# Head scales moved into the softmax, a rotation moved to GpSimd, and a reordered third mixer, in a one-core diffusion backbone

### What does this kernel compute?

```python
q = rms_norm(q.reshape(b, n, n_heads, HEAD_DIM), q_norm)
k = rms_norm(k.reshape(b, n, n_kv, HEAD_DIM), k_norm)
...
q, k = apply_rope(q, ang_hd), apply_rope(k, ang_hd)
...
s = jnp.einsum('bqhgd,bkhd->bhgqk', qi, k).astype(jnp.float32) * scale
...
p = jax.nn.softmax(s, axis=-1)[..., :n_keys].astype(v.dtype)
return jnp.einsum('bhgqk,bkhd->bqhgd', p, v)
```

### What was edited?

In A and B the queries are no longer scaled by their head's norm: they are rotated in place in `raw`, turned from there, and the scale goes into the row maximum and the exponential. GpSimd makes two products of the rotation and the context's gain. On even batches VectorE divides the last probabilities before it looks for the next maximum, now in every mixer. ScalarE copies turned queries and keys ahead of the exponentials wherever no projection fills the batch, so in D too. In C the turns of queries and keys wait for different things, the values' matmuls of context tokens (`"c"`) are put between them, and the third group's tiles alternate between two PSUM banks. The diff, cut:

```diff
@@ -138,7 +138,9 @@
 def proj_bank(kind, g, t):
-    return (t, B_P - t if kind == "C" else (B_P, B_O, B_WARM)[t % 3], B_P)[min(g, 2)]
+    if kind == "C" and g == 2:
+        return (B_P, B_O)[t % 2]
+    return (t, (B_PT[1], B_O, B_PT[0], B_P)[t] if kind == "C" else (B_P, B_O, B_WARM)[t % 3], B_P)[min(g, 2)]
 def per_pair(kind):
...
@@ -487,7 +497,7 @@
                 else:
                     v["raw"] = [part(f"raw{i}", [P, TT, QKV_W]) for i in range(4)]
                     v["nrm"] = part("nrm", [P, TT, nh * HD])
-                    v["qn"] = part("qn", [P, TT, (HPG[kind] + 2) * HD])
+                    v["qn"] = part("qn", [P, TT, 2 * HD if kind in "AB" else 4 * HD])
                     v["g"] = part("g", [P, nh * HD])
                     v["qt"] = rbc[:, 0:N_TOK].unsqueeze(1)
                     v["kt"] = part("kt", [P, 1, N_TOK])
...
@@ -516,13 +527,16 @@
         def head_scales(kind, g):
-            hrs = tiles[kind]["hrs"]
-            return hrs[g % len(hrs)][:, 0:TT * 2].rearrange("p (t h) -> p t h", h=2)
+            hrs, nh = tiles[kind]["hrs"], HPG[kind] + (KVPG[kind] if kind != "C" else 0)
+            return hrs[g % len(hrs)][:, 0:TT * nh].rearrange("p (t h) -> p t h", h=nh)
         def query_scale(kind, p, i, t):
-            return head_scales(kind, p)[:, t, i:i + 1] if kind == "C" else scale_of[kind]
+            if kind == "D":
+                return scale_of[kind]
+            h = 2 * (p % per_pair(kind)) + i
+            return head_scales(kind, p // per_pair(kind))[:, t, h:h + 1]
         def turned_out(kind, p):
@@ -685,6 +699,21 @@
                                                    ap=[[1, GRID_W], [RPB_W, 6], [1, GRID_W]])
                                            ).then_inc(bias_in[g % 2], 16)
+                def rotate(g):
+
+
+                    raw = v["raw"][g % 4][:, :, 0:(HPG[kind] + KVPG[kind]) * HD]
+                    pair = "p t (e two) -> p t e two"
+                    pool.wait_ge(mixer_in, n_loads[kind])
+                    pool.wait_ge(gains_made.sem, gains_made.after(s))
+                    pool.wait_ge(raw_ready.sem, raw_ready.after((s, g), TT - 1))
+                    for e in range(2):
+                        pool.tensor_tensor(v["rope"].rearrange(pair, two=2)[:, :, :, e],
+                                           raw[:, 1:TT].rearrange(pair, two=2)[:, :, :, 1 - e],
+                                           v["sg"].rearrange(pair, two=2)[:, :, :, e], ALU.mult)
+                    pool.wait_ge(rsq_ready.sem, rsq_ready.after((s, g)))
+                    pool.tensor_tensor(raw[:, 0, :], raw[:, 0, :], v["g"][:], ALU.mult).then_inc(rope_ready.sem, 1)
+
                 if kind == "D":
                     load_bias(0)
                     load_bias(1)
@@ -702,6 +731,8 @@
                     if kind == "C" and g == 0:
                         at = 2 * TT
                         power(v["hrs"][0][:, 0:at], v["hms"][:, 0:at], c_q_ms_ready, "q ms", c_q_rs_ready)
+                    if kind in "AB":
+                        rotate(g)
                     power(v["hrs"][g % len(v["hrs"])][:, at:nh], v["hms"][:, at:nh], hms_ready, (s, g), hrs_ready)
                     if kind == "C":
                         if g == 0:
...
@@ -844,7 +875,7 @@
                 if g >= 2 and k0 == 0:
                     n = raw_ready.at[(s, g)] + t
-                    pe.wait_ge(raw_ready.sem, n)
+                    pe.wait_ge(raw_ready.sem, n - 1 if kind == "C" and g == 2 and t else n)
                 project(s, g, t, range(k0, k1))
             def first_projection(s):
@@ -859,20 +890,25 @@
                             pe.wait_ge(h_ready.sem, h_ready.after(s, 2 * k + t))
                         project(s, 0, t, (k,))
-            def turn_qk(s, p):
+            def turn_qk(s, p, types):
                 kind = stage_kind(s)
                 v = tiles[kind]
                 g = p // per_pair(kind)
-                pe.wait_ge(qn_ready.sem, qn_ready.after((s, g)))
-                if kind == "C":
+                if kind != "C":
+                    pe.wait_ge(qn_ready.sem, qn_ready.after((s, g)))
+                elif "q" in types:
+                    pe.wait_ge(c_rotated.sem, c_rotated.after((s, g)))
+                    if p == 0:
+                        pe.wait_ge(raw_ready.sem, raw_ready.after((s, 1), 2))
+                else:
+                    pe.wait_ge(qn_ready.sem, qn_ready.after((s, g)))
                     pe.wait_ge(kr_scaled.sem, kr_scaled.after((s, g)))
-                if p == 0 and kind == "C":
-
-                    pe.wait_ge(raw_ready.sem, raw_ready.after((s, 1), proj_tiles(kind) - 1))
                 if p >= 2:
                     pe.wait_ge(pt_ready.sem, pt_ready.after((s, p - 2, 1), 1))
                 for i, (what, n, w) in enumerate(qkt_types(kind, p)):
+                    if what not in types:
+                        continue
                     bank = B_PT[i % 2]
                     if i >= 2:
                         pe.wait_ge(qkt_ready.sem, qkt_ready.after((s, p), i - 2))
@@ -881,9 +917,10 @@
                             src = v["qn"][:, t, 2 + n, :] if what == "k" else v["qraw"][g % 2][:, t, n, :]
                             mm = pe.transpose(ps[0:w, bank, t * P:(t + 1) * P], src, ident[:])
                     else:
-                        at = (p % per_pair(kind)) * P if what == "q" else HPG[kind] * HD
+                        at = (p % per_pair(kind)) * P if what == "q" else 0 if kind in "AB" else HPG[kind] * HD
+                        src = v["raw"][g % 4] if what == "q" and kind in "AB" else v["qn"]
                         for t in range(TT):
-                            mm = pe.transpose(ps[:, bank, t * P:(t + 1) * P], v["qn"][:, t, at:at + P], ident[:])
+                            mm = pe.transpose(ps[:, bank, t * P:(t + 1) * P], src[:, t, at:at + P], ident[:])
                     mm.then_inc(qkt_made.sem, 1)
             def scores(s, b):
@@ -937,7 +974,9 @@
                                           tiles[kind]["p"][b % 3][:, i, n * P:(n + 1) * P], ident[:])
                     mm.then_inc(pt_made.sem, 1)
-            def values(s, b):
+            def values(s, b, tiles_of):
+
+
                 kind = stage_kind(s)
                 v = tiles[kind]
@@ -963,14 +1002,17 @@
                 def turned(i, col):
                     return v["pt"][2 * (b % 2) + i][:, col:col + P]
-                if x == 0:
+                if b == 0 and kind == "C":
+                    pe.wait_ge(raw_ready.sem, raw_ready.after((s, 2), proj_tiles(kind) - 1))
+                if x == 0 and "c" in tiles_of:
                     for i in range(2):
-                        pe.matmul(out(i, 0), val(0, i), turned(i, 0), start=True, stop=True)
-                for n in range(3):
+                        mm = pe.matmul(out(i, 0), val(0, i), turned(i, 0), start=True, stop=True)
+                for n in range(3 if "l" in tiles_of else 0):
                     for i in range(2):
                         mm = pe.matmul(out(i, lat), val(n + 1, i), turned(i, at + n * P),
                                        start=(n == 0), stop=(n == 2))
-                mm.then_inc(o_made.sem, 1)
+                if x == 1 or tiles_of != "l":
+                    mm.then_inc(o_made.sem, 1)
             def output(s, m, p):
@@ -1133,7 +1175,11 @@
                     for t in range(TT - 1):
                         projection(s, 1, t)
                     projection(s, 1, TT - 1, 0, KD - 2)
-                turn_qk(s, 0)
+                if kind == "C":
+                    turn_qk(s, 0, "q")
+                    turn_qk(s, 0, "k")
+                else:
+                    turn_qk(s, 0, "qk")
                 if kind != "C":
                     projection(s, 1, TT - 1, KD - 2, KD)
                 pe.wait_ge(mixer_in, n_loads[kind])
@@ -1148,10 +1194,19 @@
                     for piece in fills(kind, b):
                         if not piece[-1]:
                             projection(s, *piece)
-                    if b >= 3:
-                        values(s, b - 3)
-                    if b % 2 == 1 and b + 1 < BATCHES:
-                        turn_qk(s, (b + 1) // 2)
+                    turn = b % 2 == 1 and b + 1 < BATCHES
+                    if turn and kind == "C":
+                        if b >= 3:
+                            values(s, b - 3, "l")
+                        turn_qk(s, (b + 1) // 2, "q")
+                        if b >= 3:
+                            values(s, b - 3, "c")
+                        turn_qk(s, (b + 1) // 2, "k")
+                    else:
+                        if b >= 3:
+                            values(s, b - 3, "cl")
+                        if turn:
+                            turn_qk(s, (b + 1) // 2, "qk")
                     for piece in fills(kind, b):
                         if piece[-1]:
                             projection(s, *piece)
@@ -1269,8 +1324,7 @@
```

(79 more changed lines are left out.)

### What does the profiler show before the change?

How to read it: one execution, slowest core, us unless ns; L and a number is a source line. 1 busy time by engine, 2 the same in 40 slices (tenths; PEclk the granted TensorE clock), 3 DMA queues, 4 the chain that set the end, 5 groups by cost and what they waited for, 6 DMA issues and landing times.

```text
span 2951.1 us, 44365 instructions
## 1 busy us (share of the span) xinstructions
PE 2904.3 (98%) x17591; PEld 2811.0 (95%) x17591; DVE 2278.3 (77%) x3487; ACT 1253.2 (42%) x2001; POOL 133.6 (5%) x143
## 2 busy tenths in 40 slices
PE   8999999999999999999999999999999999999999
PEld 6999879999999988999999987899999999989999
DVE  5889887888787877888888876678888887767653
ACT  3332464443333256443333348644333334554432
POOL 0000110000000010000000012000000001310000
PEclk9999999999999999999999999999999999999999
DMA  7656304555555512455555531255555555324332
GB/s 284 209 211 217 142 32 171 185 209 199 183 191 187 215 58 93 182 192 210 190 186 193 213 104 41 72 199 192 198 199 184 190 220 177 108 67 178 128 140 95
DMA packets 87721, 490.21 MB, mean 166 GB/s; under 512 B 11824, under 2 KB 13168, under 8 KB 51376
## 3 DMA queue, kind: packets, MB, share of 16 engines
q1 hardware_dynamic: 83696, 480.42, 44.3%
q0 software_dynamic: 3904, 8.24, 1.1%
HBM read 485.33 MB, written 3.29 MB: 166 GB/s over the span
## 4 chain that ended last, share of the span: by engine, by line
PE 62%; issue 29%; DVE 5%; ACT 2%; DMA 1%; POOL 0%; SPq 0%; DVEq 0%; POOLq 0%; ACTq 0%
PE ps L792 20%; PE ps L797 10%; PE ps L811 9%; PE ps L832 6%; PE ps L995 4%; PE ps L815 4%; PE ps L776 2%; DVE F_junk L1531 1%; PE ps L936 1%; PE ps L971 1%; DMA boot<-in_mod_w 1%; PE ps L1069 1%; DVE w_lo L1511 1%; PE ps L917 1%; PE ps L921 1%
## 5 line engine op out<-in xcount | busy, mean ns | idle before, releaser
L792 PE MATMUL ps<-h_hi,w_hi 128*128 128x386 f32 x2688 | 908.1, 338 | 0.0
L792 PE MATMUL ps<-h_lo,w_hi 128*128 128x386 f32 x2688 | 893.3, 332 | 0.0
L1511 DVE TENSOR_TENSOR w_lo<-w_raw,w_hi 128x2048 fp32r<-128x2048 f32 (+3 forms) x282 | 706.2, 2504 | 33.6 <-ACT w_hi L1183 33.3
L1531 DVE CUSTOM_DVE_ANT_0 F_junk<-F_slab,cond,mod_b 128x1024 f32<-128x1024 f32 x544 | 706.4, 1298 | 13.1 <-DVE mod L1531 0.5
L1183 ACT ACTIVATE w_hi<-w_raw 128x2048 fp32r<-128x2048 f32 (+4 forms) x278 | 578.7, 2082 | 15.1 <-DMA w_raw<-in_ffn_dn 11.2
L792 PEld LDWEIGHTS ps<-h_lo,w_hi 128*128 128x128 f32 x2688 | 512.5, 191 | 0.0
L792 PEld LDWEIGHTS ps<-h_hi,w_hi 128*128 128x128 f32 x2688 | 503.0, 187 | 0.0
L797 PE MATMUL ps<-h_hi,w_lo 128*128 128x386 f32 x2688 | 494.3, 335 | 0.0
L811 PE MATMUL ps<-F_act_hi,w_hi 128*128 128x384 f32 x1408 | 473.6, 336 | 0.0
L811 PE MATMUL ps<-F_act_lo,w_hi 128*128 128x384 f32 x1408 | 473.3, 336 | 0.0
L797 PEld LDWEIGHTS ps<-h_hi,w_lo 128*128 128x128 f32 x2688 | 468.9, 187 | 0.0
(11 more groups left out here) (363 smaller groups left out, 3321.3 us busy)
## 6 DMA issues: line engine op xcount, KB each, us to landing
w_raw<-in_ffn_gu SPq DMA_DIRECT2D x176, 1024.0 KB, 4.8
F_slab<-in_mod_w SPq DMA_DIRECT2D x272, 512.0 KB, 5.6
w_raw<-in_ffn_dn SPq DMA_DIRECT2D x64, 1408.0 KB, 6.5
w_raw<-in_d_w SPq DMA_DIRECT2D x8, 1536.0 KB, 6.6
boot<-in_mod_w SPq DMA_DIRECT2D x8, 1024.0 KB, 10.6
w_raw<-in_a_w SPq DMA_DIRECT2D x4, 1536.0 KB, 6.4
w_raw<-in_b_w SPq DMA_DIRECT2D x4, 1536.0 KB, 6.4
w_raw<-in_c_w SPq DMA_DIRECT2D x8, 544.0 KB, 3.7
```

What stands on the lines that cost most here:

```text
L792: pe.matmul(ps[:, 2 * par + u, 0:N_MOVE], w[0][:, k, u, :], h[:, k, :], start=(k == 0 and h is h_hi), stop=False)
L1511: dve.tensor_tensor(w_lo[par][:, 0:w], w_raw[par][:, 0:w], w_hi[par][:, 0:w], ALU.subtract).then_inc(w_split_lo.sem, 1)
L1531: dve.tensor_tensor_reduce(out=junk[:], in0=w, in1=cond[:, c, :], scale=scale, scalar=mod_b[:, n:n + 1], op0=ALU.mult, op1=ALU.add, accum_ ...
```

### How fast was the old version?

| | before |
|---|---|
| time, median of 3 | 2951.76 us |
| profiled execution: its time | 2952.97 us |
| its span | 2951.1 us |
| TensorE matmul busy | 2904.3 us (98%) |
| VectorE busy | 2278.3 us (77%) |
| ScalarE busy | 1253.2 us (42%) |
| GpSimd busy | 133.6 us (5%) |
| mean granted TensorE clock | 0.998 |

### Faster or slower?

New time over old: 0.9987, so close to no change.

The changed kernel takes 2948.45 us against 2952.36 us of the kernel before (medians of 20 runs each), a ratio of 0.9987 with a 95% interval of 0.9981 to 0.9993: faster by 3.9 us, not by 8.5.

What follows compares the result with a forecast made beforehand. TensorE, busy for 98% of the span, was taken to bound the kernel. Gains of 5 + 1.5 + 2.5 + 1.5 + 2 = 12.5 us, two thirds kept as 8.5, gave 2943.3 us, range 2936 to 2950.

Steps and rivals of the forecast that it cites:

- their terms: C and D: 1.5 us (second bank), 2.5 (copied queries), 1.5 (scaled keys) in C, and 2 us (turned keys) in D.
- I expect about two thirds of these waits to go, some 5 us: A and B: dividing before the next maximum and lighter VectorE work cut TensorE's 5.5 and 1.7 us waits for divided probabilities.
- A's maximum gets one small instruction more, which gives little back: A: the row maximum gets one more small linked instruction, giving back little; no size stated.
- 1.5 us from a second bank: C: the third group's projection waits 2.3 us for its single bank; two banks remove about 1.5 us.
- 2.5 us from value matmuls between query and key turns: C: key turns wait 3.4 us in eight places for query copies; two value matmuls between remove about 2.5 us.
- 1.5 us from query turns that no longer wait for keys: C: of the 2.3 us wait for scaled keys, query turns that no longer wait for them fill 1.5 us.
- 2 us from copying the turned keys first: D: TensorE waits 2.9 us for turned keys where no projection fills the batch; copying first takes 2 us off.
- the sum: All four mixers: expected gains of 5 + 1.5 + 2.5 + 1.5 + 2 = 12.5 us before any give-back.
- An in-order pipeline gives part of the gain back, so two thirds are kept: Whole gain: copies ahead of exponentials delay that batch's probabilities, so 8.5 us of 12.5 are kept.
- The strongest way to the other side: A and B: GpSimd's products, about 2.8 us a group, delay scales and rotated heads; 16 us lost, about 2955 us; chance unstated.

### Why was the prediction half right?

The direction was right, the time lies in the range of 2936 to 2950 us, and C and D gained as forecast or more. But the gain was 3.9 us (0.13%) where 8.5 were forecast and a gain of over 0.2% had the chance 0.68, because A and B lost time where they were to gain. That the time still lies in the range is partly luck: C and D won 9.9 us where their terms add up to 7.5, and the range was wide.

**Main cause.** In A and B the change divides the last probabilities before it looks for the next row maximum, on even batches. That ends one wait and makes longer ones: the maximum comes later, so do the exponentials, so does the copy of the values' result that stands behind them on ScalarE, and TensorE's next values need that bank. With the order of A and B alone put back in the changed kernel, the time is 2941.35 us, 7 below the changed kernel's 2948.33 (in a second series of runs) and 0.4% below the kernel before. The order has its full price only together with the new arithmetic; with the old arithmetic in A and B it costs 3.7 us. The part of that arithmetic that was timed by itself is the scale: the exponentials of A and B now read it from memory and take 677 ns in place of 590. In the new order they stand on that chain: in one batch of A 2.28 us pass from the first exponential to the copy, before 1.89. That they make the other half this way is argued and not shown, as the profile with the scale alone added has only 1.3 us more of named waits in A and B, but 13.7 us with TensorE at half its clock there.

| C and D changed in all four, us | A's, B's old arithmetic | new arithmetic |
|---|---|---|
| maximum first in A and B (old order) | 2941.51 | 2941.35 |
| division first (new order) | 2945.18 | 2948.33 |

**Point by point.**

- *"I expect about two thirds of these waits to go, some 5 us"* (the 5.5 and 1.7 us that TensorE waited for divided probabilities in A and B). This step failed. The named waits did go, 7.2 to 0.7 us, but A and B grew by 5.0 and 1.7 us: 6.5 us of waiting for the low part of A's result came in their place, and the waits for copied probabilities in A and B rose from 1.5 to 7.8 us. The step looked at what an earlier division releases, and not at what stands behind the maximum that it delays.
- *A's maximum gets one small instruction more, which gives little back.* Small it is (162 ns a time), but the price of the new scale on the exponentials was left out of the sum: about 88 ns on each, six in a pair of batches. With A's and B's arithmetic otherwise the old one, the scale from memory alone took the division-first kernel from 2945.18 to 2950.5 us; with the maximum first, the whole new arithmetic, this scale included, cost nothing.
- *In C, 1.5 us from a second bank, 2.5 us from value matmuls between query and key turns, 1.5 us from query turns that no longer wait for keys: 5.5 us.* C became 5.5 us shorter (747.0 to 741.5). That the sum came out so exactly is partly luck, as the parts differ: the wait for the bank fell by 1.1 us (2.3 to 1.2), the wait for copied queries by 3.0 (3.4 to 0.4), and the wait of 2.3 us for scaled keys went whole, while 1.0 us of waiting for copied probabilities is new. The price of the value matmuls was misread, too: it was taken as two matmuls of 277 ns one after the other, 0.55 us, but matmuls overlap, and between the turns around 1799 us four of them take 0.44 us together. No run separates the parts of C's change.
- *In D, 2 us from copying the turned keys first.* That wait fell by 2.1 us (2.9 to 0.8). D became 4.4 us shorter, since the 1.4 us of waiting for divided probabilities and 0.7 us for normed heads (`D_kout`) went too, against 1.2 us of new waiting for copied probabilities and 0.3 us for a low part, and because the profile of the kernel before had 3.4 us at half the TensorE clock at D's end, at most 1.7 us lost, that the changed one had not. Ahead of that fall TensorE was busy for 8.3 of 12.5 us. D's last 70 us by windows, before and after (the granted clock is the number ahead of the last two; the other columns are busy us and instructions of the engines):

```profile
2600.00:2672.00 72.00, 67.77 (x486) 61.79 (x485) 51.22 (x90) 39.13 (x89) 9.50 (x10) 0.98 0.21 69
```

```profile
2596.00:2667.00 71.00, 69.48 (x515) 63.78 (x512) 52.68 (x93) 41.97 (x95) 10.56 (x12) 1.00 0.23 74
```

- *An in-order pipeline gives part of the gain back, so two thirds are kept.* Of the 12.5 us of the sum 3.9 were kept, less than a third, and the give-back was no general share: all of it is in A and B. With only the parts for C and D in the kernel, it takes 2941.51 us, 11.9 below the kernel before; 9.5 of that are in C and D, where 7.5 had been summed.
- *The strongest way to the other side was GpSimd, whose products would make scales and rotations late.* Its three products take 3.4 us a group in A and 4.1 in B, more than the 2.8 estimated, but the loss didn't come: with the maximum first in A and B, the new arithmetic, GpSimd's part included, costs nothing (2941.35 against 2941.51 us).

### What carries over to other kernels?

Moving an instruction ahead on an in-order engine also moves back what it overtakes: follow the overtaken one's readers to the engine that sets the end, through the order of each engine between, before counting the wait that goes. A reordering can end the very waits it was meant for and still lengthen its stage, as in A and B here, so time it stage by stage, from the starts of the same instructions. An operand that makes each of many short instructions longer can be free in one order (A and B with the maximum first) and cost 5.3 us in another (division first), so price it together with the order it will run in.

### What did the hardware show?

In A and B an exponential whose scale is read from memory took 453 to 454 ns for 128 columns and 675 to 678 ns for 384, in place of 364 and 590 to 591 with an immediate scale: 85 to 90 ns more each, at both widths. The Trainium skill (ScalarE: Activation LUTs, What ACT_TABLE_LOAD costs) states about 93 ns for each per-partition operand of an activation, and these rows come close to it.

VectorE slows where GpSimd's new products run beside it. The timeline of the changed kernel in A:

```profile
400.74 2.16 POOL L711 TENSOR_TENSOR A_rope<-A_raw,A_sg 128x320 f32<-128x320 f32 x2 [3.98 <-ACT A_raw L1312]
...
400.95 0.99 DVE L1925 TENSOR_TENSOR A_stat<-A_stat 128x2 f32<-128x2 f32 x1
...
402.18 1.54 DVE L1931 TENSOR_TENSOR A_p<-A_p,A_stat 128x768 f32<-128x768 f32 x1
```

A sum of two columns took 0.99 us, and a division 1.54 us; in A of the kernel before, without these products, no instruction of these two lines took more than 0.16 and 0.96 us. The Trainium skill (SBUF — State Buffer, Who interferes with whom) says that a VectorE instruction with two inputs in SBUF contends with GpSimd's reads, and these instructions have two. In the mean it is small: the divisions in A went from 777 to 826 ns.
